# First chunk of x in sixteen transfers on two queues, and the first norm's inverse made with tokens across partitions

**Profiler page.** How to read it: one execution, slowest core, us unless ns; L and a number is a source line. 1 busy time by engine, 2 the same in 40 slices (tenths; PEclk the granted TensorE clock), 3 DMA queues, 4 the chain that set the end, 5 groups by cost and what they waited for, 6 DMA issues and landing times.

```text
span 538.3 us, 8615 instructions; the slowest of 8 cores (528.2 to 538.3 us)
## 1 busy us (share of the span) xinstructions
PE 511.2 (95%) x3083; PEld 488.0 (91%) x3083; DVE 426.6 (79%) x662; ACT 373.6 (69%) x670; POOL 263.0 (49%) x221
## 2 busy tenths in 40 slices
PE   7789999999999999999998999999999998979996
PEld 6378988999999999999988999999999986879995
DVE  3288999989999999999779877596466888757653
ACT  4367899899988988978987455475345656657542
POOL 0056536644773575359857523433034434856441
PEclk9898999999999999999998999999999999989999
DMA  2498553221233100223232274434346422317102
GB/s 104 160 296 117 46 33 32 50 40 42 31 31 32 30 0 2 79 80 118 78 119 78 79 226 163 135 106 132 109 146 191 162 79 80 118 44 250 60 21 79
DMA packets 21713, 50.83 MB, mean 94 GB/s; under 512 B 4136, under 2 KB 11048, under 8 KB 21544
## 3 DMA queue, kind: packets, MB, share of 16 engines
q1 hardware_dynamic: 21672, 50.30, 34.7%
HBM read 48.67 MB, written 1.62 MB: 93 GB/s over the span
## 4 chain that ended last, share of the span: by engine, by line
PE 34%; DVE 33%; ACT 16%; issue 8%; POOL 3%; DMA 3%; SPq 2%; ACTq 0%; POOLq 0%; DVEq 0%
PE psum L1490 30%; DVE conv_out L1096 9%; DVE root_then_scan L1128 5%; DVE operand_a L1062 3%; DMA w_raw<-w_big 3%; DVE psum L1107 3%; DVE w_split L1073 2%; DVE psum L1079 2%; ACT root_then_scan L840 2%; SPq L532 2%; ACT decay L821 2%; ACT conv_out L803 1%; ACT L811 1%; DVE inv_rms L1067 1%; POOL operand_a L641 1%
## 5 line engine op out<-in xcount | busy, mean ns | idle before, releaser
L1490 PE MATMUL psum<-operand_a,w_split 128*128 128x420 f32 (+4 forms) x1392 | 265.7, 345 | 14.6 <-DVE w_split L1073 5.6
L1490 PEld LDWEIGHTS psum<-operand_a,w_split 128*128 128x128 f32 x1392 | 247.7, 192 | 24.3 <-DVE w_split L1073 9.2
L1490 PE MATMUL psum<-operand_b_hi,w_split 128*128 128x260 f32 (+2 forms) x560 | 119.8, 303 | 0.1
L611 POOL TENSOR_TENSOR square_sum<-square_sum,square 128x420 f32<-128x420 f32 (+3 forms) x55 | 63.1, 1148 | 88.8 <-ACT square L771 87.6
L1490 PEld LDWEIGHTS psum<-operand_b_hi,w_split 128*128 128x128 f32 x560 | 92.7, 188 | 1.9 <-issue 1.4
L1490 PE MATMUL psum<-operand_b_lo,w_split 128*128 128x260 f32 (+2 forms) x280 | 84.0, 300 | 0.0
L1096 DVE SCALAR_TENSOR_TENSOR conv_out<-psum,vec,conv_out 128x416 f32<-128x416 f32 (+1 forms) x120 | 76.3, 636 | 8.6 <-ACT conv_out L803 6.9
L1073 DVE TENSOR_TENSOR w_split<-w_raw,w_split 128x1024 fp32r<-128x1024 f32 x55 | 75.4, 1377 | 4.7 <-ACT w_split L757 4.7
L627 POOL TENSOR_TENSOR conv_lo<-conv_out,conv_hi 128x416 fp32r<-128x416 f32 (+1 forms) x40 | 43.6, 1089 | 64.4 <-ACT conv_hi L763 64.2
L757 ACT ACTIVATE w_split<-w_raw 128x1024 fp32r<-128x1024 f32 x68 | 71.0, 1047 | 4.6 <-DMA w_raw<-w_big 4.6
L620 POOL TENSOR_TENSOR input_then_h<-input_then_h,root_then_scan 128x416 f32<-128x416 f32 (+1 forms) x40 | 52.5, 1323 | 16.5 <-ACT root_then_scan L840 16.5
(11 more groups left out here) (174 smaller groups left out, 777.1 us busy)
## 6 DMA issues: line engine op xcount, KB each, us to landing
w_raw<-w_big SPq DMA_DIRECT2D x68, 512.0 KB, 3.3
x_then_resid<-x SPq DMA_DIRECT2D x24, 210.0 KB, 5.9
w_pairs_raw<-w_pairs SPq DMA_DIRECT2D x8, 256.0 KB, 3.6
x_then_resid<-x SPq DMA_DIRECT2D x8, 208.0 KB, 12.2
x_then_resid<-x SPq DMA_DIRECT2D x8, 194.0 KB, 4.6
y_out<-y SPq DMA_DIRECT2D x4, 260.0 KB
w_ri_raw<-w_ri SPq DMA_DIRECT2D x1, 1024.0 KB, 13.2
p_raw<-p SPq DMA_DIRECT2D x1, 388.0 KB, 6.6
```

Source lines behind the costliest of these rows:

```text
L611: nc.gpsimd.tensor_tensor(ACC[:, 0:w], ACC[:, 0:w], SQ[:, k % 2, 0:w], ALU.add).then_inc(added[o].sem, 1)
L1490: ins = nc.tensor.matmul(bank(p), w_part(j, part)[:, row + k, :], x, start=(k == 0 and n == 0), stop=(k == nk - 1 and n == 2))
```

**Old kernel.**

| | before |
|---|---|
| median of 3 runs (lowest to highest) | 535.98 us (534.27 to 537.21) |
| the profiled execution: time, span of its slowest core | 540.13 us, 538.3 us |
| spans of cores 0 to 7 | 538.3, 535.8, 535.3, 534.1, 529.9, 528.2, 536.8, 536.6 us |
| busy share of core 0: PE, DVE, ACT, POOL | 95%, 79%, 69%, 49% |
| DMA rate of core 0 in the first three of 40 slices (13.5 us each) | 104, 160, 296 GB/s |

**Computes.**

```python
def _rmsnorm(x, g):
    xf = x.astype(jnp.float32)
    xf = xf * lax.rsqrt(jnp.mean(xf * xf, axis=-1, keepdims=True) + EPS)
    return (xf * g.astype(jnp.float32)).astype(x.dtype)

def _mixer_a(u, h0, conv_prev, w_in, cw, cb, wr, br, wi, bi, lam, w_out):
    xg = u @ w_in                       # u = _rmsnorm(x, norm_g[0]), D_MODEL = 1024
    xb, gate = xg[..., :D_RNN], xg[..., D_RNN:]
    xc, conv_new = _causal_conv(xb, conv_prev, cw, cb)
    ...
```

**Modification.** The first chunk of x comes in sixteen transfers, each of 16 partitions by four tiles by 416 tokens; eight are issued by SyncE and eight, with weight block 0 ahead of them, by ScalarE. Tiles 0 to 3 wait for eight transfers, tiles 4 to 7 for the other eight. The identity matrix is loaded ahead of weight blocks 1 to 7. The first mean square is made with the squares as weights and one column of ones moving: four groups of 105 tokens, with the tokens across partitions. Root and reciprocal then work on 105 x 4 values, VectorE multiplies them into four diagonals, one matmul with ones in the second product (after four of its eight tiles) spreads them over all partitions, and ScalarE copies the result to where the inverse was.

```diff
+FIRST_TILES, FIRST_ROWS = 4, 16
+FIRST_GROUPS, BANK_FIRST, SPREAD_AT = 4, 7, 4
+GROUP = (OVER + CHUNK) // FIRST_GROUPS
...
+        def first_x(i, j):
+
+            rows, k = slice(j * FIRST_ROWS, (j + 1) * FIRST_ROWS), slice(i * FIRST_TILES, (i + 1) * FIRST_TILES)
+            return XH[rows, k, OVER:OVER + CHUNK], A["x"][rows, k, 0:CHUNK]
+
+        def x_arrived(g, k):
+            if not g:
+                return x_first_in[k // FIRST_TILES], 128 // FIRST_ROWS
+            return x_in[k], arrivals(g)
...
             sp.dma_start(VEC[:], A["vec"]).then_inc(vec_in.sem, 16)
-            load_x(0, 0)
-            load_weights(0)
-            for k in range(1, KT):
-                load_x(0, k)
+            for i in range(KT // FIRST_TILES):
+                for j in range(0, 128 // FIRST_ROWS, 2):
+                    sp.dma_start(*first_x(i, j)).then_inc(x_first_in[i].sem, 16)
+            sp.dma_start(IDN[:], A["ident"]).then_inc(consts_in.sem, 16)
             for j in range(1, RING):
                 load_weights(j)
                 if j == 3:
                     sp.dma_start(WRI_RAW[:, 1], A["w_ri"]).then_inc(ri_in.sem, 16)
-            sp.dma_start(IDN[:], A["ident"]).then_inc(consts_in.sem, 16)
...
             def root(n):
                 act.wait_ge(ms_done.sem, ms_done.at(n + 1))
+                if n == 0:
+                    nc.scalar.activation(FIRST_INV, PSUM[0:GROUP, BANK_MS, 0:FIRST_GROUPS], ACT.Sqrt, scale=1.0 / D,
+                                         bias=EPT[0:GROUP, 0:1]).then_inc(root_done.sem, 1)
+                    return
...
+            nc.scalar.dma_start(w_raw(0), A["w_big"][0]).then_inc(w_arrived(0)[0].sem, 16)
+            for i in range(KT // FIRST_TILES):
+                for j in range(1, 128 // FIRST_ROWS, 2):
+                    nc.scalar.dma_start(*first_x(i, j)).then_inc(x_first_in[i].sem, 16)
             act.wait_ge(dve_setup.sem, 2)
...
                 if s == 0:
                     split_high(2)
+                    act.wait_ge(first_spread.sem, 1)
+                    nc.scalar.activation(inv_rms(0), PSUM[:, BANK_FIRST, 0:SLOT_W], ACT.Copy).then_inc(first_inv.sem, 1)
                     act.wait_ge(ri_in.sem, ri_in.at(1))
...
             def inverse(n):
                 dve.wait_ge(root_done.sem, root_done.at(n + 1))
+                if n == 0:
+                    dve.wait_ge(consts_in.sem, consts_in.at(1))
+                    link(v.reciprocal(FIRST_INV, FIRST_INV))
+                    v.tensor_tensor(FIRST_DIAG, IDN[0:GROUP, 0:GROUP].unsqueeze(1).to_broadcast(
+                        [GROUP, FIRST_GROUPS, GROUP]), FIRST_INV.unsqueeze(2).to_broadcast(
+                        [GROUP, FIRST_GROUPS, GROUP]), ALU.mult).then_inc(first_diag.sem, 1)
+                    dve.wait_ge(first_inv.sem, 1)
+                    return
                 link(v.reciprocal(inv_rms(n), inv_rms(n)))
...
                     for k in range(KT):
                         project(0, ready, k, k + 1, frees)
                         pe.wait_ge(squared["in0"].sem, squared["in0"].at(k + 1))
-                        ms = nc.tensor.matmul(PSUM[:, BANK_MS, 0:width(0)], ONE[:], TR[:, k, 0:width(0)],
-                                              start=(k == 0), stop=(k == KT - 1))
+                        for i in range(FIRST_GROUPS):
+                            ms = nc.tensor.matmul(PSUM[0:GROUP, BANK_MS, i:i + 1], TR[:, k, i * GROUP:(i + 1) * GROUP],
+                                                  ONE[:, 0:1], start=(k == 0 and i == 0),
+                                                  stop=(k == KT - 1 and i == FIRST_GROUPS - 1))
                     ms.then_inc(ms_done.sem, 1)
+                    continue
+                if s == 1:
+                    project(s, None, 0, SPREAD_AT)
+                    pe.wait_ge(first_diag.sem, 1)
+                    nc.tensor.matmul(PSUM[:, BANK_FIRST, 0:SLOT_W], ONE[0:GROUP, :],
+                                     FIRST_DIAG.rearrange("p a b -> p (a b)"), start=True,
+                                     stop=True).then_inc(first_spread.sem, 1)
+                    project(s, None, SPREAD_AT)
                     continue
```

More of the change, by code:

```diff
@@ L67, in arrivals @@
 def arrivals(g):
-    return g + 1 + int(g == LAST)
+    return g + int(g == LAST)
 def flat(t):
@@ L399, in build @@
         assert place[0] <= nc.sbuf_usable_end, place[0]
+        FIRST_DIAG = SQ[0:GROUP].rearrange("p a b -> p (a b)")[:, 0:SLOT_W].rearrange("p (a b) -> p a b", a=FIRST_GROUPS)
+        FIRST_INV = DEN[0:GROUP, 0, 0:FIRST_GROUPS]
         D_FIRST, D_LATER, OLD, OLD_T = (MASKS[:, i, :] for i in range(4))
@@ L474, in build @@
         x_in = [stage(f"x_in{k}", 16) for k in range(KT)]
+        x_first_in = [stage(f"x_first_in{i}", 16) for i in range(KT // FIRST_TILES)]
         a_free = stage("a_free")
@@ L505, in build @@
         states_done = stage("states_done")
+        first_diag, first_spread, first_inv = stage("first_diag"), stage("first_spread"), stage("first_inv")
         last_square, diag_done, spread = stage("last_square"), stage("diag_done"), stage("spread")
@@ L530, in load_x @@
             def load_x(g, k):
-                if not g:
-                    sp.dma_start(XH[:, k, OVER:OVER + CHUNK], A["x"][:, k, 0:CHUNK]).then_inc(x_in[k].sem, 16)
-                    return
                 sp.wait_ge(x_lo.sem, x_lo.at(KT * (g - 1) + k + 1))
@@ L774, in x_square @@
             def x_square(g, k):
-                act.wait_ge(x_in[k].sem, x_in[k].at(arrivals(g)))
+                arrived, n = x_arrived(g, k)
+                act.wait_ge(arrived.sem, arrived.at(n))
                 square("in0", k, g, xh(g, k), g)
```

**After the run.** The edit cost 1.8% of the run time.

| | before | after |
|---|---|---|
| median time (lowest to highest) | 536.6 us (534.27 to 566.46, 4 runs) | 547.43 us (546.74 to 548.54, 4 runs) |
| ratio after to before | | 1.0184, 95% interval 1.0142 to 1.0227 |
| the profiled execution: time, span of its slowest core | 540.13 us, 538.3 us | 547.0 us, 545.2 us |
| mean span of the eight cores | 534.4 us | 543.8 us |
| first matmul of the first product, mean of eight cores | 9.9 us | 15.8 us |

The kernel became slower by 1.8%, and the interval of the ratio lies wholly above 1. The median of before is over 4 runs, one of them disturbed (566.46 us); the ratio leaves that run out. In both later sets of runs, those of the experiments, the kernel before took 537.84 us, and 547.43 us are 1.0178 of that. The last four rows of the table are read from the timeline of each core.

A forecast was written before the change was run, and what follows sets the result against it. Up to the first convolution input x's first chunk, then VectorE bound it; after the change TensorE bounds the first product. Convolution input from 36.9 to 28.3 us gains 8.6 us on core 0; 7.5 from 535.98 gives 528.5 us, range 524.5 to 535.0.

The forecast's parts named there:

- At an estimated 1.6 us a tile, eight tiles end near 25 us.: First product, bound by TensorE: eight tiles at an estimated 1.6 us each, ending near 25 us.
- The count of the loads: First mean square: four matmuls with the squares as weights in place of two, taken as eight loads.
- the loads' length from the tail: First mean square: about 1.0 us with eight loads, if the tail's 6 loads in 0.73 us hold.
- strongest way to slower: First product: 16-row transfers no faster, half chunks late, TensorE idles, loses its clock, longer loads not hidden: 540 us; slower 0.09.
- That idle time takes the clock away: First product: with late half chunks TensorE idles and loses its clock; part of the slower case, 540 us.
- the slow cores' x would come like core 5's: First chunk of x, from two queues: slow cores come near core 5's arrival, 15.31 us against core 0's 25.91 us.
- ScalarE would start at about 9 us: Start of the kernel: tiles 0 to 3 wait for half of the chunk (852 KB); ScalarE starts at about 9 us.
- the shorter reciprocal saves its time: Inverse before the first convolution input: reciprocal shrinks from 2.78 us to a few columns; convolution input at about 28.3 us.
- what the start gains or loses is kept to the end: Reciprocal's start to the end: 504.2 and 505.8 us on cores 0 and 5, so gains stay nearly one for one.

**Why the prediction was wrong.**

It forecast 528.5 us (524.5 to 535.0), a gain of some 7.5 us; the change cost 1.8%, and the kernel took 547.4 us.

**The main cause.** The new mean square of the first chunk uses the squares as weights and moves a single column: per tile eight loads and eight one-column matmuls. In the changed kernel the granted clock is 0.5 on all eight cores from 20 to 35 us, the stretch in which TensorE does these, although it is busy without a pause. The first product then takes 20.2 us on every core, and the first convolution input comes at 41.6 us in the mean of the cores instead of 33.8 us. Moving 128 columns of ones in place of one, and nothing else, brought the clock back within the product and the kernel from 547.4 to 541.6 us (from 1.0184 to 1.0053 of the kernel before); with 44 warm-up matmuls in place of 22 besides, 540.0 us (1.0044). So the low clock is worth some 1.3 to 1.4 of the 1.8% lost. It is not the whole distance to the forecast: with the clock at 1.0 on seven of eight cores (in its profiled execution) the kernel still gained nothing on the one before. That kernel began its first product at 14.4 us in the mean of the cores instead of 9.9 us, and the first tap (the first multiplication) of its convolution waited 2 us longer (both below).

**The step that failed: "At an estimated 1.6 us a tile, eight tiles end near 25 us."** The count of the loads was right. At 2.4 GHz a tile takes 1.33 us, seen on the one core that kept its clock when the changed kernel was given 44 warm-up matmuls: its product ran from 13.2 to 23.8 us, its convolution input came at 27.7 us (the prediction had 28.3) and it ended at 528.9 us. But in the changed kernel itself the clock was 1.2 GHz, a tile took 2.50 us, and the product ended at 33.5 to 38.1 us. The prediction took the loads' length from the tail of the kernel before (six in 0.73 us), where the clock was high and warm-up matmuls run between the groups, and carried it into a stretch where the clock was not always high even in the kernel before (0.66, 1.00 and 0.66 from 10 to 25 us on core 0, in windows of 5 us). It named late half chunks and a lost clock as its strongest way to slower, and both came; but it laid the clock to idle time, and sized the outcome at 540 us.

**That idle time takes the clock away** is half true. The Trainium skill, page "TensorE: Matmul & The Clock Gate", section "HAM oscillation — how this bites in real kernels", says that waits for DMA between groups of matmuls throttle TensorE. The trace agrees for the stretch ahead of the product: after a wait of 8.75 us on core 5 the clock was 0.50. Idle time does not account for what followed: with 44 warm-up matmuls the product began at 1.0 on all eight cores, and on seven the clock fell to 0.5 within it, on six of them in windows where TensorE was busy 5.00 of 5.00 us. With the mean square as before, under the same late transfers, the clock recovered within the product (0.50, 0.72 and 1.00 in three windows of 5 us).

**That the slow cores' x would come like core 5's**, from two queues, was wrong for most cores. On six of them the second half of x reached ScalarE only at 18.6 to 25.2 us; core 5 had had all of it by 15.31 us before. From 10 to 20 us core 5 now moved 86 to 89 GB/s, the rate of core 0 before, and so did three others. The Trainium skill, page "DMA: Bandwidth & Descriptors", section "Issuing engines are not separate DMA queues", says that transfers started by two engines run on the same DMA engines and interleave; the rates agree on these cores. Cores 0 and 1 got all tiles without a second wait, and it gained them nothing, as their product was bound by TensorE.

**That ScalarE would start at about 9 us** was wrong too. It started on x at 10.4 to 15.0 us. On core 5 its eight transfers took 10.41 us to issue, with the small operations of the setup behind them, and the half chunk was there only at 14.39 us. The first product began 6 us later than before (15.8 against 9.9 us). Taken by itself the price is small: with the new transfers and the old mean square and inverse the kernel took 539.0 us, 1.0029 of the kernel before, for its first product, once begun, no longer waits tile by tile for x (13.2 us from the first matmul to the root on its slowest core; before, core 0 took 19.6 us).

**That the shorter reciprocal saves its time** held as a length (2.78 to 0.18 us) and not as a gain. With the new inverse alone and the transfers as before, the kernel took 541.7 us, 1.0065 of the kernel before. There the reciprocal of core 3 started 4.1 us after the root, because a chain of softplus operations stands ahead of it in VectorE's program; and from its start to the convolution input it was 3.22 us, against 2.81 us before, as diagonal, spreading matmul and copy took the place of the long reciprocal. The clock was 0.5 from 15 to 35 us on that core, and its second product, in which the spreading matmul stands, ran at that clock.

**That what the start gains or loses is kept to the end** was right in kind: from the first convolution input to the end it is 500.6 us before and 502.2 us after, in the mean of the cores. The other 1.6 us go with a wait that the prediction left out: ScalarE copies `w_ri` (1.91 us) after the inverse now instead of while it waits for it, and the first tap starts 2.62 us after the convolution input instead of 0.67 us (means of the cores). It goes with the new inverse: it is 2.61 to 2.62 us in all five kernels that have it, with the old transfers too, and 0.70 us with the new transfers and the old inverse. From the tap to the end of the span it is 499.9 us before and 499.6 us after.

**Why the two parts together cost more (1.8%) than their sum alone (0.3% and 0.65%)** can be read from the four traces, one execution of each kernel, in the mean of the cores. From the first matmul to the root it is 17.4 us before, 17.5 us with the new inverse alone, 12.9 us with the new transfers alone, and 20.2 us with both. With the old transfers the product takes about as long as x takes to arrive, and hides the slow tiles; with the new ones it starts 5 to 6 us later, and only short tiles make that good.

What stays open: why one core of eight kept its clock with the same instructions and the others did not; why some cores receive x at 89 GB/s and others faster; and how the loss that is left with 128 columns and 44 warm-up matmuls (0.4%) divides between the late start and the later tap.

**What to carry to other kernels.**

A length of a TensorE instruction is good only at the clock it was read at: when work is moved, read the granted clock of the stretch it moves to, and price it at both levels. A sum over partitions with the data as weights and one column moving looks cheap, and here it held the clock at half although TensorE was busy without a pause; in a stretch where TensorE bounds the kernel, a form that moves many columns can be faster with more work. Transfers split over two issuing engines and gathered under one wait of half the data delay the first work (here from 9.9 to 15.8 us), so look first at when the earliest consumer starts.

**What the runs showed of the hardware.**

- In the same product, with the same weight loads, the granted clock was 0.50 to the end on all eight cores with one-column matmuls (20 to 35 us), and back at 0.79 to 1.00 from 20 to 25 us with 128-column ones.
- With one-column matmuls and 44 warm-up matmuls the clock fell from 1.0 to 0.5 on seven of eight cores, on six of them while TensorE was busy in all of the window (5.00 of 5.00 us); the eighth core kept 1.0 with the same instructions, and ended 12.7 us before the slowest (528.9 against 541.6 us).
- At the high clock, eight loads with one-column matmuls and the three of the product took 1.33 us; with 128 columns 1.44 us. The 127 further columns of eight matmuls cost 0.11 us.
- Eight transfers of 104 KB from ScalarE's queue held that engine's sequencer for 10.41 us on core 5, and for 4.51 us on core 0 of the same execution.
- A VectorE operation on 128x8 values took 2.4 us on six cores of the kernel before, beside a split of a weight block on GpSimd that had begun 0.03 to 0.04 us earlier, and 0.17 us on the two cores where that split began later.
